# The first 24 input tiles of an expert layer multiplied in plain fp32, without a split of their weights

### Which function is being tuned?

```python
def peer_ffn(x, w_q, subkeys, u_tab, v_tab):
    ...
        q = (xb @ w_q).reshape(n, PEER_HEADS, 2, PEER_HALF)
        s = jnp.einsum('nhpc,pkc->nhpk', q, sk)              # scores of 128 keys, twice per head
        sv, si = lax.top_k(s, PEER_TOPK)                     # 16 best of each half
        cand = sv[:, :, 0, :, None] + sv[:, :, 1, None, :]
        fv, fi = lax.top_k(cand.reshape(...), PEER_TOPK)     # 16 best of the 256 sums
        ...
        gw = jax.nn.softmax(fv, axis=-1)
        act = jax.nn.gelu(jnp.einsum('nhkd,nd->nhk', u_tab[eid], xb))
        coef = gw * act
        return jnp.einsum('nhk,nhkd->nd', coef, v_tab[eid])
```

### What was edited?

The first 24 input tiles (`PLAIN = QUERIES + U_PICK`) are multiplied by `plain_in`, which reads the ring slot as it is, in eight plain fp32 products. ScalarE's copies and VectorE's subtractions for them are left out, and the counts of the semaphores are shifted by 24. The other input tiles and all output tiles stay split.

```diff
@@
+PLAIN = QUERIES + U_PICK
@@ def split_before(stage):
-        total += 0 if n else weight_blocks(tensor)
+        total += 0 if n else weight_blocks(tensor) - (PLAIN if tensor.startswith("peer") else 0)
@@ TensorE, peer
+                def plain_in(u, blk):
+                    wait_filled(blk)
+                    if u >= 2:
+                        pe.wait_ge(gelu_made, u + (KEYS * lb - 1))
+                    for k in range(KD):
+                        last = mm(ps[:, 4 + u % 2, 0:T], ring[:, blk[0], k * P:(k + 1) * P], x[:, LAT, k, :],
+                                  start=(k == 0), stop=(k == KD - 1))
+                    last.then_inc(block_used, 1)
...
                 def early_input(u):
-                    place.steps(pe, 1, 1, lambda _, par, b: go_in(u, u % 2, b[0], b[0][2] + (w_base - first - QUERIES + 1)))
+                    place.steps(pe, 1, 1, lambda _, par, b: plain_in(u, b[0]) if u < PLAIN else
+                                go_in(u, u % 2, b[0], b[0][2] + (w_base - first - QUERIES - PLAIN + 1)))
 
                 for m in range(QUERIES):
                     place.steps(pe, 1, 1, lambda _, par, b: query(m, b[0]))
-                    place.steps(pe, 1, 1, lambda _, par, b: go_in(m, m % 2, b[0], w_base + m + 1))
+                    place.steps(pe, 1, 1, lambda _, par, b: plain_in(m, b[0]))
                     score(m)
@@ ScalarE, peer
                 def ahead(u):
 
-                    place.at = first + (2 * u + 1 if u < QUERIES else u + QUERIES)
-                    place.steps(act, 1, 1, lambda _, par, b: high(b[0], 5 if u < QUERIES else SPLIT - 1))
+                    if u >= PLAIN:
+                        place.at = first + u + QUERIES
+                        place.steps(act, 1, 1, lambda _, par, b: high(b[0], SPLIT - 1))
...
-                ahead(0)
-                ahead(1)
@@ VectorE, peer
                 def early_low(u):
-                    place.at = first + (2 * u + 1 if u < QUERIES else u + QUERIES)
-                    place.steps(dve, 1, 1, lambda _, par, b: low(b[0], w_base + u + 1))
-
-                def top16(batch, low_between):
+                    if u >= PLAIN:
+                        place.at = first + u + QUERIES
+                        place.steps(dve, 1, 1, lambda _, par, b: low(b[0], w_base + u - PLAIN + 1))
+
+                def top16(batch):
...
-                    low_between()
...
-                    top16(batch, lambda: early_low(2 * h + 2))
+                    top16(batch)
...
-                early_low(0)
-                early_low(1)
                 for h in range(PH + 1):
                     best_of(h)
-                    early_low(2 * h + 3)
...
                 key_of(PH - 2)
-                early_low(QUERIES + 4)
...
-                early_low(QUERIES + 5)
-                early_low(QUERIES + 6)
                 dve.wait_ge(k_keep, 2 * (l - 1))
                 tables()
-                early_low(QUERIES + 7)
```

More of the change, by code:

```diff
@@ L1157, in go_in @@
                     last.then_inc(block_used, 1)
+                def plain_in(u, blk):
[6 more added lines that the diff above has]
+                    last.then_inc(block_used, 1)
                 def go_out(j, ph, blk, opens=False, final=False):
                     pe.wait_ge(coef_ready, j + (KEYS * lb + 1))
-                    pe.wait_ge(w_low, blk[2] + (w_base - first - QUERIES + 1))
+                    pe.wait_ge(w_low, blk[2] + (w_base - first - QUERIES - PLAIN + 1))
                     token_rows(ph, blk, opens, final)
@@ L1200, in both @@
                     go_out(j, ph, b[0], opens)
-                    go_in(j + AHEAD, bank, b[1], b[1][2] + (w_base - first - QUERIES + 1))
+                    go_in(j + AHEAD, bank, b[1], b[1][2] + (w_base - first - QUERIES - PLAIN + 1))
                 place.steps(pe, 1, 2, lambda _, par, b: both(0, 0, 0, b, opens=True))
@@ L2209, in both @@
                     for blk in b:
-                        low(blk, blk[2] + (w_base - first - QUERIES + 1))
+                        low(blk, blk[2] + (w_base - first - QUERIES - PLAIN + 1))
                 def tail(j, blk):
                     weighed(j, blk, 2)
-                    low(blk, blk[2] + (w_base - first - QUERIES + 1))
+                    low(blk, blk[2] + (w_base - first - QUERIES - PLAIN + 1))
                 place.at = first + EARLY
```

### What does the profiler show before the change?

How to read it: one execution, slowest core, us unless ns; L and a number is a source line. 1 busy time by engine, 2 the same in 40 slices (tenths; PEclk the granted TensorE clock), 3 DMA queues, 4 the chain that set the end, 5 groups by cost and what they waited for, 6 DMA issues and landing times.

```text
span 3450.1 us, 52714 instructions
## 1 busy us (share of the span) xinstructions
PE 3162.0 (92%) x20312; PEld 2725.2 (79%) x20312; DVE 2083.7 (60%) x3709; ACT 1246.9 (36%) x1886; POOL 111.5 (3%) x135
## 2 busy tenths in 40 slices
PE   6978998999878999688999999999789899999998
PEld 2547987985758978477998999887678899999886
DVE  1474554553445540459995666784539996666686
ACT  1143443441224421122553444433422454444433
POOL 0110000000000000003000000000002100000000
PEclk9999999999989999799999999999889999999999
DMA  7504554545114533033556655674224466666663
GB/s 270 180 1 166 188 183 170 184 176 194 69 49 153 185 133 128 16 119 123 197 219 225 222 204 206 225 241 140 85 92 145 155 227 238 206 221 206 212 241 138
DMA packets 190525, 580.70 MB, mean 168 GB/s; under 512 B 16768, under 2 KB 61824, under 8 KB 185504
## 3 DMA queue, kind: packets, MB, share of 16 engines
q1 hardware_dynamic: 185120, 541.04, 44.9%
q10 hardware_dynamic: 4608, 33.56, 2.3%
q0 software_dynamic: 640, 4.00, 0.3%
HBM read 543.92 MB, written 34.60 MB: 168 GB/s over the span
## 4 chain that ended last, share of the span: by engine, by line
PE 82%; DVE 11%; ACT 4%; DMA 1%; issue 1%; DVEq 0%; ACTq 0%; SPq 0%; POOL 0%; POOLq 0%
PE ps L930 29%; PE ps L971 26%; PE ps L921 4%; PE ps L806 4%; PE ps L764 4%; PE ps L1172 3%; PE ps L809 2%; DVE w_split L2075 1%; PE ps L900 1%; PE ps L959 1%; ACT arena L1425 1%; PE ps L953 1%; PE ps L885 1%; DVE arena L1685 1%; PE ps L1137 1%
## 5 line engine op out<-in xcount | busy, mean ns | idle before, releaser
L930 PE MATMUL ps<-x_split,w_split 128*128 128x256 f32 x9312 | 1190.6, 286 | 72.5 <-DVE w_split L2075 39.8
L930 PEld LDWEIGHTS ps<-x_split,w_split 128*128 128x128 f32 x9312 | 1165.7, 194 | 97.0 <-issue 77.6
L971 PE MATMUL ps<-w_split,h_split 128*128 128x512 f32 x3864 | 916.6, 391 | 4.9 <-DVE w_split L2075 4.9
L971 PEld LDWEIGHTS ps<-w_split,h_split 128*128 128x128 f32 x3864 | 714.2, 189 | 146.4 <-issue 5.3
L2075 DVE TENSOR_TENSOR w_split<-ring,w_split 128x1024 fp32r<-128x1024 f32 x512 | 627.9, 1227 | 325.6 <-ACT w_split L1532 324.8
L1532 ACT ACTIVATE w_split<-ring 128x1024 fp32r<-128x1024 f32 x512 | 541.2, 1058 | 390.1 <-PE ps L971 352.1
L1887 DVE TENSOR_TENSOR w_split<-ring,w_split 128x1024 fp32r<-128x1024 f32 x198 | 242.3, 1226 | 237.8 <-ACT w_split L1497 237.8
L1497 ACT ACTIVATE w_split<-ring 128x1024 fp32r<-128x1024 f32 x198 | 209.1, 1059 | 330.4 <-PE ps L930 227.1
L1540 ACT ACTIVATE arena<-ps 128x256 f32<-128x256 f32 (+1 forms) x256 | 98.6, 385 | 460.8 <-PE ps L930 459.0
L921 PE MATMUL ps<-arena,ring 128*128 128x256 f32 (+1 forms) x672 | 154.1, 393 | 7.4 <-DVEq L1679 4.5
L806 PE MATMUL ps<-arena,ring 128*128 128x512 f32 (+1 forms) x416 | 154.8, 526 | 4.8 <-ACTq L1278 4.8
(11 more groups left out here) (264 smaller groups left out, 2439.4 us busy)
## 6 DMA issues: line engine op xcount, KB each, us to landing
ring<-in_peer_u SPq DMA_DIRECT2D x256, 512.0 KB, 3.5
ring<-in_peer_v SPq DMA_DIRECT2D x256, 512.0 KB, 4.3
ring<-in_ffn_in SPq DMA_DIRECT2D x132, 512.0 KB, 3.2
ring<-in_ada SPq DMA_DIRECT2D x96, 512.0 KB, 4.4
ring<-in_ffn_out SPq DMA_DIRECT2D x66, 512.0 KB, 3.2
spread_rows<-arena ACTq DMA_DIRECT2D x32, 1024.0 KB, 3.9
arena<-spread_rows SPq DMA_DIRECT2D x20, 1536.0 KB, 8.7
ring<-in_pq SPq DMA_DIRECT2D x32, 512.0 KB, 3.2
```

Source lines behind the costliest of these rows:

```text
L930: last = mm(dst, w_split[:, w, wp, at:at + P], rhs[rp], start=(first and i == 0), stop=(final and i == 2), skip_group_check=shared)
L971: last = mm(ps[:, 2 * r + c, :], h_split[:, ph, hp, r * P:(r + 1) * P], w_split[:, b[3], wp, c * 512:(c + 1) * 512], start=(first and i == ...
```

### How long did it take before?

| | |
|---|---|
| time, median of three | 3460.69 us (3453.43 to 3462.86) |
| the profiled execution | 3451.77 us, span 3450.1 us |
| TensorE (PE) busy | 3162.0 us, 92% of the span |
| VectorE (DVE) busy | 2083.7 us, 60% |
| ScalarE (ACT) busy | 1246.9 us, 36% |
| chain that ended last | PE 82%, DVE 11%, ACT 4% |
| first query tile of the first expert layer | starts at 1499.72 us |
| first `spread` product of it | starts at 1661.42 us |
| the same two in the second expert layer | 2560.84 and 2722.77 us |
| DVE busy from 1500 to 1610 us | 89.82 of 110.00 us |
| DVE busy from 1610 to 1640 us | 29.49 of 30.00 us |

### Did it help?

The kernel needs nearly the same time, 0.37% less.

The changed kernel took 3444.39 us (median of 8 runs, 3440.38 to 3451.83), the kernel before 3458.05 us (8 runs, 3452.41 to 3465.88). The ratio is 0.9963, with a 95% interval of 0.9952 to 0.9974: faster by 12.8 us of 3458, give or take 4. The profiled execution took 3440.38 us, with a span of 3438.7 us, 11.4 us under that of before.

The account below looks back on a forecast made before the run. VectorE's chain was taken to set the tail before the spreading, TensorE the bound behind it. About 5.5 us a layer, 11 to 12 in both, led to 3449 us, range 3437 to 3459.

Parts of the forecast that it names:

- What a plain tile costs: On TensorE, a plain input tile takes about 3.45 us against 2.9 us for a split one, 0.54 us more.
- Beside the queries: At the 16 query tiles, about 9 us of removed stalls and 8.6 us of slower products nearly cancel.
- The tail: After the last scores, VectorE's chain loses five low parts, 6.2 us; picks about 1642, spreading near 1656 instead of 1661.4.
- A sixth low part: Before the first comparison tables, the low part standing there goes, giving another 1.2 us.
- The lower clock: After TensorE's wait of some 5.6 us for the picks, its next tile runs about 2 us longer.
- the sum's size in the trace: Over the expert layers, spreading starts about 5.5 us earlier a layer, 11 to 12 us in both.
- the last scores, put down as unmoved: At the end of the query stretch, the last scores still come near 1619 us.
- The way to the other side: Plain tiles cost 3.62 us, three tiles after the wait about 5.4 each; kernel ends about 3467 us; slower 0.05.

### Why was the prediction right, and where it was off?

The forecast was 3449 us, 11 to 12 us under before; measured were 3444.39 us and a gain of 12.8 us (9 to 17). The main cause of the gain is that VectorE's chain from the last scores to the picks lost its five subtractions. With five such subtractions put back there alone, on other data and with nobody waiting for them, the kernel took 3461.10 us and was level with before (ratio 1.0009), and the picks came 29.4 us behind the last scores where the changed kernel has 23.7. From the first query tile to the first spreading product the two expert layers together are 9.4 us shorter in the traces; where the measured gain beyond that comes from is open.

- **What a plain tile costs.** Forecast: 3.45 us against 2.9 for a split one. A plain tile starts 3.46 us behind the start of a query tile, and five of them take 17.43 us with the tail of the last. The Trainium skill, "FP8 and Floating Point Precision", section "TensorE Precision Notes", says that true fp32 makes four passes through the array. The trace comes near it: a plain product takes 0.43 us (3.46 us for eight), one recorded matmul of a split tile 0.12 us (14.63 us for 120), a ratio of about 3.5.
- **Beside the queries (the first 16 tiles, each behind a query tile) the change cancels.** Forecast: 9 us of stalls go, 8.6 us of slower products come. Measured from the first query tile to the last scores: 118.65 us before and 119.00 after, in the second layer 118.86 and 119.44. With only those 16 tiles plain the kernel took 3455.82 us, a ratio to before of 0.9999; with only the other 8 plain it was level with the changed kernel, 0.9958 against 0.9954 in the same rounds. So 16 of the 24 tiles of the change bring nothing that these runs show. Yet they remove six of the 13 waits for low parts that TensorE had before, or 7.5 of the 20.0 us: so much TensorE still waits with only the other 8 tiles plain.
- **The tail (from the last scores to the spreading, with the other 8 tiles).** Forecast: picks near 1642 us, a wait of TensorE of 5.6 us, spreading near 1656. Measured: 1642.8, 5.84 us, 1656.96. A sixth low part, ahead of the first comparison tables, was to give another 1.2 us: from VectorE's first step with the turned picks to the spreading it took 6.93 us before and 5.79 after.
- **The lower clock.** Forecast: about 2 us, on the tile behind the wait. Its size was right: with TensorE kept at work in that wait, the spreading came 2.0 and 2.2 us earlier in the two layers. Its place was only half right: the turning of the picks stands first, and takes 2.93 us with the lower clock against 1.61.
- **The step that was off is the sum's size in the trace.** Forecast were 5.5 us a layer; the two stretches gave 4.93 and 4.51 us, 9.4 and not 11 to 12. The slower products beside the queries were put too low: a query tile and the input tile behind it took 6.91 us and not the 6.33 of a pair without a stall, 0.58 us more, or 9.3 us for 16. So the last scores, put down as unmoved, came 0.35 and 0.58 us later in their stretch. The rest is some tenths between the picks and the spreading, where the lower clock cost 2.0 to 2.2 us.
- **What made up for it was not forecast.** Of the 11.4 us by which the profiled execution is shorter, 2.35 lie where the two kernels do the same work: the last store of the spread rows landed sooner, TensorE's first output tile waited 2.12 us and not 3.31, and then took 2.97 us and not 5.46, at a granted clock of 1.00 and not 0.50. That this brought the total nearer to the forecast is luck. A slow first output tile came in five of 16 expert layers of the eight profiled executions, and in only one of the two of the kernel before, so one and the same code has it or not.
- **What stays open.** In further runs the changed kernel was 15.9 us under before (10.4 to 21.4), and the one with only the 8 tail tiles plain 19.7 us (15.2 to 24.2) and 14.5 us (8.6 to 20.1). The 9.4 us of the traces lie below two of these three intervals. So the change may gain some us elsewhere too, a rarer slow output tile for one; no run settles it. Two medians of one and the same kernel were 3438.95 and 3443.72 us, so that differences of 5 us between sets of runs say little.

The way to the other side, in which the clock stays low for all three tiles after the wait at 5.4 us each, did not come: the three took 11.23 us together, 0.7 more than at the full clock.

### What carries over to other kernels?

A wait that is removed is a gain only if the remedy costs less: 7.5 of the 20.0 us of waits stood beside the queries, and slower products took all of it back and up to 0.6 us more. Look for the stretch in which the helper engine's own chain sets the end, and take work out of that chain; here 8 tiles a layer gave the whole 9.4 us of the traces. Where this opens a wait on TensorE, look at the granted clock behind it: filling a wait of 5.84 us with idle products brought the spreading 2 us earlier in each layer of the trace, though the kernel's time stayed the same (3444.48 us against 3444.39).

### What did the runs show of the hardware?

GpSimd got faster though none of its work changed. Its two sums ahead of the last candidates, and its last products, in the changed kernel:

```profile
1628.66 1.22 POOL L647 TENSOR_TENSOR arena<-arena 128x256 f32<-128x256 f32 x2 [9.48 <-DVE arena L2128]
...
1638.32 3.22 POOL L657 TENSOR_TENSOR arena<-arena 128x256 f32<-128x256 f32 x4 [4.42 <-DVE arena L2138]
```

and with five subtractions put back on VectorE, the first line being one of them:

```profile
1638.76 1.22 DVE L2095 TENSOR_TENSOR w_split<-x 128x1024 fp32r<-128x1024 f32 x1
...
1638.93 2.13 POOL L647 TENSOR_TENSOR arena<-arena 128x256 f32<-128x256 f32 x2 [10.61 <-DVE arena L2134]
...
1652.22 3.99 POOL L657 TENSOR_TENSOR arena<-arena 128x256 f32<-128x256 f32 x4 [5.87 <-DVE arena L2144]
```

The sums took 1.22 us with no subtraction beside them and 2.13 us with one, the products 3.22 and 3.99 us. In the changed kernel VectorE's last sum of the picks waits 0.61 us for those products. With the subtractions it has no wait there, as VectorE itself comes later, so the slower products are hidden. The Trainium skill, "SBUF — State Buffer", section "SBUF: two separate sides", says that a VectorE instruction with two inputs in SBUF and a GpSimd instruction that reads SBUF exclude each other for a whole instruction; the trace agrees: the sums took 0.91 us longer, and 1.05 us of the subtraction were left when they began.
